# Delta rule's values convolved in token order on shifted copies instead of on turned tiles, and a changed head: one table load moved, two zero products added

### What does this kernel compute?

```python
def _causal_conv_silu(x, w):
    kw = w.shape[0]
    s = x.shape[1]
    xp = jnp.pad(x, ((0, 0), (kw - 1, 0), (0, 0)))
    y = sum(w[j].astype(jnp.float32) * xp[:, j:j + s] for j in range(kw))
    return jax.nn.silu(y)
...
    qkv = _causal_conv_silu(dn_qkv, dn_conv_w)
    dq, dk_, dv_ = jnp.split(qkv, 3, axis=-1)
    dq = _l2norm(_heads(dq, DN_HEADS))
    dk_ = _l2norm(_heads(dk_, DN_HEADS))
    dv_ = _heads(dv_, DN_HEADS)
...
    rhs = jnp.concatenate([vc * bc[..., None], kc * (bc * jnp.exp(gam))[..., None]], axis=-1)
    sol = lax.linalg.triangular_solve(lhs, rhs, left_side=True, lower=True, unit_diagonal=True)
```

### What does the change do?

The values are no longer turned. DMA writes three copies of the evicted values, shifted by one, two and three tokens along the partitions (the first rows of a copy are set to zero by POOL), and the four taps of the group's 512 channels as rows broadcast to all partitions. DVE multiplies the unshifted values by the last tap, POOL multiplies the three copies by the others, and DVE adds them one after another. The silu is as before; DVE then multiplies by beta in SBUF, in place. Keys and queries keep the turned convolution. In the head, ACT does a copy of one column ahead of its first scaled eviction, after the zeros of DVE, and PE gets another product of zeros of 512 columns after the first pair of transposes and one of 256 columns after the second.

```diff
+    def token_conv(g, slot):
+        put(slot - 2, "vrows", g)
+        put(slot, "kept", f"dv{g}")
+        put(slot + 1, "vshift", g)
+        put(slot + 2, "vtap", g, 0)
+        for z in range(1, CONV):
+            put(slot + 3 + z, "vtap", g, z)
+        put(slot + 8, "convsilu", f"dv{g}")
...
-        put(s + 36, "dv", g, 0), put(s + 36, "dv", g, 1)
+        put(s + 36, "dv", g)
...
             if key == "u1" and m == 0:
-                e.matmul(gemm[0][0][:, :], xfer[:, 0:P], xfer[:, 0:NC], start=True, stop=True)
+                for i in range(2):
+                    e.matmul(gemm[0][i][:, :], xfer[:, 0:P], xfer[:, 0:NC], start=True, stop=True)
+            if key == "u1" and m == 1:
+                e.matmul(gemm[0][0][:, 0:T], xfer[:, 0:P], xfer[:, 0:T], start=True, stop=True)
...
-        def dv(g, i):
-            w.wait_ge(*at("dve:convsilu", f"dv{g}"))
-            p, y = open_bank("dv", g, i), blk("y", f"dv{g}")
-            for h in range(HB):
-                m = turn(p[:, h * P:(h + 1) * P], y[:, h * T + i * P:h * T + (i + 1) * P])
-            m.then_inc(sem("pe:dv"))
...
             load(cst[:, P:4 * P], a["const_first"][:, P:4 * P], "dma:constants")
+            w.wait_ge(sem("dve:zeros"), 1)
+            copy(table_ready[:, :], xfer[:, 0:1])
...
+        def vrows(g):
+            c = 2 * DN_W + g * NC
+            for z in range(2):
+                load(claim("taps", g, z).rearrange("p (j n) -> p j n", j=2),
+                     a["dn_conv_w"][0, 2 * z:2 * z + 2, c:c + NC].unsqueeze(0).broadcast_to([P, 2, NC]), "dma:vrows")
+
+        def vshift(g):
+            v = by_tile(blk("raw", f"dv{g}"))
+            w.wait_ge(*at("act:kept", f"dv{g}"))
+            w.wait_ge(*at("dve:kept", f"dv{g}"))
+            for j in range(1, CONV):
+                S = by_tile(claim("shifted", g, j))
+                load(S[j:P], v[0:P - j], "dma:vshift")
+                load(S[0:j, 1], v[P - j:P, 0], "dma:vshift")
...
+        def vtap(g, z):
+            y = claim("y", f"dv{g}") if z == 0 else blk("y", f"dv{g}")
+            if z == 0:
+                w.wait_ge(*at("dma:vrows", g))
+                w.wait_ge(*at("act:kept", f"dv{g}"))
+                w.wait_ge(*at("dve:kept", f"dv{g}"))
+                tt(by_tile(y), by_tile(blk("raw", f"dv{g}")), over(tap_row(g, 0), 1, NT), ALU.mult).then_inc(sem("dve:vtap"))
+            else:
+                w.wait_ge(*at("dve:vtap", g, z - 1))
+                w.wait_ge(*at("pool:vtap", g, z))
+                tt(y, y, blk("shifted", g, z), ALU.add).then_inc(sem("dve:vtap"))
...
-        def dv(g, i):
-            bv, hb = claim("bv", g), stat(NT * HB, "hb", g)
-            w.wait_ge(*at("pe:dv", g, i))
-            tt(heads(bv, i), by_head(bank("dv", g, i)), over(hb[:, i * HB:(i + 1) * HB], 2, P), ALU.mult
-               ).then_inc(sem("dve:dv"))
+        def dv(g):
+            y, hb = units(blk("y", f"dv{g}")), stat(NT * HB, "hb", g)
+            w.wait_ge(*at("dve:convsilu", f"dv{g}"))
+            w.wait_ge(*at("dve:dss:ck", g))
+            tt(y, y, over(hb, 2, P), ALU.mult).then_inc(sem("dve:dv"))
...
+        first_rows_zero = {}
+
+        def vshift(g):
+            for j in range(1, CONV):
+                first_rows_zero[g, j] = w.mark(e.memset(claim("shifted", g, j)[0:j, 0:NC], 0.0))
+
+        def vtap(g, z):
+            if z == 0:
+                return
+            S = by_tile(blk("shifted", g, z))
+            w.wait_ge(*at("dma:vrows", g))
+            w.wait_ge(*at("dma:vshift", g))
+            w.wait_ge(w.own, first_rows_zero[g, z])
+            tt(S, S, over(tap_row(g, z), 1, NT), ALU.mult).then_inc(sem("pool:vtap"))
```

More of the change, by code:

```diff
@@ L247, in side_table @@
     for g in range(4):
-        for key in (f"dk{g}", f"dq{g}", f"dv{g}"):
+        for key in (f"dk{g}", f"dq{g}"):
             if key != "dk0":
                 kept_conv(key, END[key])
+        token_conv(g, END[f"dv{g}"])
         put(END[f"dz{g}"], "tanh", f"dz{g}")
@@ L379 @@
     "scalars": ("gate0", "gate1", "gate2", "fsum", "rel0", "rel1"),
-    "conv": ("convturn", "convtap", "convsilu"),
+    "conv": ("convturn", "convtap", "convsilu"), "vconv": ("vrows", "vshift", "vtap"),
     "delta": ("dnorm", "dss", "drhs", "ddecay", "dmask", "dsc", "dinv", "dT", "dX", "dY", "dv", "du0",
@@ L401 @@
 for _engine, _names in {
-        "pe": "cols0 cols xturn gate1 fsum rel1 convturn dnorm dsc dX dv du0 dbu du1 do dout chan mdec mscore "
+        "pe": "cols0 cols xturn gate1 fsum rel1 convturn dnorm dsc dX du0 dbu du1 do dout chan mdec mscore "
               "mturn mnum mout ggate2 gsum gscore gkend gstate go gout alog aturn apv fturn",
@@ L405 @@
                "ggabs ggexp ggln gkend gsq gout aexp aturn apv fturn",
-        "dve": "cols xturn kept silu gate0 gate2 fsum rel0 rel1 convtap convsilu dsc dT dX dv dbu do "
+        "dve": "cols xturn kept silu gate0 gate2 fsum rel0 rel1 vtap convtap convsilu dsc dT dX dv dbu do "
                "dgate mdec mm mden mgate mgated yb yhalf ya yres x1w gload ggate0 ggate2 ggate3 gscore ggated anorm res2 res4 fact "
                "fturn fweight",
-        "pool": "nscale dss drhs dmask donorm dgate mrhs msq gsq anorm tail"}.items():
+        "pool": "nscale vtap dss drhs dmask donorm dgate mrhs msq gsq anorm tail"}.items():
     for _name in _names.split():
@@ L414, in signals @@
 def signals(engine, name, args, part):
+    if name == "vtap" and engine == "pool":
+        return args[1] > 0
     if name == "apv" and engine == "act":
@@ L449, in block_table @@
             n = number_of(key) if key not in ("gq", "gk") else 0
-            last = {"dk": ("pe:convturn", key, 2), "dq": ("pe:convturn", key, 2), "dv": ("pe:convturn", key, 2),
+            last = {"dk": ("pe:convturn", key, 2), "dq": ("pe:convturn", key, 2),
                     "mv": ("pe:mnum", n), "gv": ("pe:go", n), "av": ("pe:apv", n, 3)}
-            live(("raw", key), ("kept", key), last.get(kind, ("pe:chan", key, 2)))
+            if kind == "dv":
+                live(("raw", key), ("kept", key), ("dve:vtap", n, 0), ("dma:vshift", n))
+                live(("y", key), ("vtap", n, 0), ("pe:du1", n))
+                for z in range(1, CONV):
+                    live(("shifted", n, z), ("vshift", n), ("dve:vtap", n, z))
+                for z in range(2):
+                    live(("taps", n, z), ("vrows", n), ("dve:vtap", n, 3))
+            else:
+                live(("raw", key), ("kept", key), last.get(kind, ("pe:chan", key, 2)))
+        if kind in ("dk", "dq"):
+            live(("y", key), ("convtap", key, 0), ("pe:dsc", n, 5))
         if kind in ("dk", "dq", "dv"):
-            live(("y", key), ("convtap", key, 0), ("pe:dv", n, 1) if kind == "dv" else ("pe:dsc", n, 5))
             live(("th", key), ("convsilu", key), ("dve:convsilu", key))
@@ L477, in block_table @@
         live(("X", g), ("dinv", g), ("pe:dY", g, 128))
-        live(("bv", g), ("dv", g, 0), ("pe:du1", g))
         live(("u", g), ("du0", g), ("pe:do", g, 1))
@@ L525, in bank_table @@
     same = {"cols0": "dve", "cols": "dve", "fsum": "dve", "rel1": "dve", "dnorm": "act", "dsc": "dve",
-            "dX": "dve", "dv": "dve", "du0": "act", "dbu": "dve", "du1": "act", "do": "dve", "dout": "act",
+            "dX": "dve", "du0": "act", "dbu": "dve", "du1": "act", "do": "dve", "dout": "act",
             "chan": "act", "mdec": "dve", "mturn": "act", "mout": "act", "gscore": "dve",
@@ L630, in _build @@
     minus_half = sb("minus_half", [P, 1])
+    table_ready = sb("table_ready", [P, 1])
     gemm = [[ctx.enter_context(nc.psum_tensor(f"gemm_{i}_{j}", [P, NC], F32)) for j in range(NT)] for i in range(2)]
@@ L668, in at @@
         return sem(signal), ORDINAL[(signal,) + args]
-    DMAS = {"dma:rel0": 32, "dma:rel1": 16, "dma:gload": 96, "dma:const2": 16,
+    DMAS = {"dma:vrows": 32, "dma:vshift": 96, "dma:rel0": 32, "dma:rel1": 16, "dma:gload": 96, "dma:const2": 16,
             "dma:cout": 16, "dma:cin": 16, "dma:nout": 128, "dma:nin": 64, "dma:unit": 16, "dma:tout": 64, "dma:tin": 64}
@@ L705, in heads, with tap_row @@
         return by_head(part(ap, i))
+    def tap_row(g, j):
+        r = CONV - 1 - j
+        return part(blk("taps", g, r // 2), r % 2)
     def by_tile(ap):
@@ L1085, in dY @@
             m.then_inc(sem("pe:dY"))
-        def dv(g, i):
-            w.wait_ge(*at("dve:convsilu", f"dv{g}"))
-            p, y = open_bank("dv", g, i), blk("y", f"dv{g}")
-            for h in range(HB):
-                m = turn(p[:, h * P:(h + 1) * P], y[:, h * T + i * P:h * T + (i + 1) * P])
-            m.then_inc(sem("pe:dv"))
         def apply_U(g, i, p):
-            U, bv = heads(blk("U", g), i), heads(blk("bv", g), i)
+            U, bv = heads(blk("U", g), i), heads(blk("y", f"dv{g}"), i)
             for h in range(HB):
@@ L1101, in du0 @@
             w.wait_ge(*at("dve:dY", g, P))
-            w.wait_ge(*at("dve:dv", g, 0))
+            w.wait_ge(*at("dve:dv", g))
```

(29 more changed lines are left out.)

### What does the profiler show before the change?

How to read it: one execution, slowest core, us unless ns; L and a number is a source line. 1 busy time by engine, 2 the same in 40 slices (tenths; PEclk the granted TensorE clock), 3 DMA queues, 4 the chain that set the end, 5 groups by cost and what they waited for, 6 DMA issues and landing times.

```text
span 2361.1 us, 28323 instructions
## 1 busy us (share of the span) xinstructions
PE 2345.2 (99%) x11364; PEld 1928.6 (82%) x11364; DVE 1431.4 (61%) x1708; ACT 1178.9 (50%) x1687; POOL 260.7 (11%) x344
## 2 busy tenths in 40 slices
PE   8999999999999999999999999999999999999998
PEld 7887888888888888888888778788888888888887
DVE  6665665575566555665865556476555455557775
ACT  6544454544445444555645455465444444445654
POOL 0053005305300530000000010000000000000000
PEclk9999999999999999999999999999999999999999
DMA  6565457546545754765675454466655665655554
GB/s 212 197 174 165 143 179 191 183 143 174 165 144 180 189 183 155 235 199 196 213 239 163 152 179 143 143 205 211 193 193 180 195 195 180 195 192 190 191 194 142
DMA packets 241425, 430.80 MB, mean 182 GB/s; under 512 B 32276, under 2 KB 36637, under 8 KB 241294
## 3 DMA queue, kind: packets, MB, share of 16 engines
q1 hardware_dynamic: 228240, 413.45, 54.7%
q10 hardware_dynamic: 13054, 15.54, 2.2%
HBM read 423.66 MB, written 5.29 MB: 182 GB/s over the span
## 4 chain that ended last, share of the span: by engine, by line
PE 96%; POOL 1%; issue 1%; ACT 1%; DMA 0%; DVE 0%; SPq 0%; ACTq 0%; POOLq 0%; DVEq 0%
PE gemm L1348 29%; PE gemm L1350 29%; PE gemm L1349 29%; PE side L943 3%; POOL arena L2325 1%; PE side L1038 1%; PE side L1271 1%; PE side L1286 0%; PE side L1310 0%; PE side L1097 0%; PE side L1240 0%; PE side L1042 0%; DVE weight_lo L1773 0%; DMA arena<-delta_blocks 0%; PE side L1154 0%
## 5 line engine op out<-in xcount | busy, mean ns | idle before, releaser
L1773 DVE TENSOR_TENSOR weight_lo<-weight_raw,weight_hi 128x1024 fp32r<-128x1024 f32 x776 | 964.6, 1247 | 734.2 <-ACT weight_hi L1376 732.3
L1376 ACT ACTIVATE weight_hi<-weight_raw 128x1024 fp32r<-128x1024 f32 x780 | 820.9, 1056 | 849.1 <-PE gemm L1350 815.2
L1348 PE MATMUL gemm<-weight_hi,x_hi 128*128 128x512 f32 x2368 | 938.3, 396 | 2.8 <-DVE weight_lo L1773 2.8
L1350 PE MATMUL gemm<-weight_hi,x_lo 128*128 128x512 f32 x2368 | 923.6, 390 | 0.0
L1349 PE MATMUL gemm<-weight_lo,x_hi 128*128 128x512 f32 x2368 | 922.6, 390 | 0.0
L1348 PEld LDWEIGHTS gemm<-weight_hi,x_hi 128*128 128x128 f32 x2368 | 445.0, 188 | 100.4 <-issue 8.6
L1350 PEld LDWEIGHTS gemm<-weight_hi,x_lo 128*128 128x128 f32 x2368 | 444.7, 188 | 94.2
L1349 PEld LDWEIGHTS gemm<-weight_lo,x_hi 128*128 128x128 f32 x2368 | 445.3, 188 | 88.9 <-issue 0.5
L1348 PE MATMUL gemm<-weight_hi,lhs_hi 128*128 128x512 f32 x736 | 287.1, 390 | 0.0
L1350 PE MATMUL gemm<-weight_hi,lhs_lo 128*128 128x512 f32 x736 | 286.4, 389 | 0.0
L1349 PE MATMUL gemm<-weight_lo,lhs_hi 128*128 128x512 f32 x736 | 286.3, 389 | 0.0
(11 more groups left out here) (197 smaller groups left out, 1016.6 us busy)
## 6 DMA issues: line engine op xcount, KB each, us to landing
weight_raw<-in_w_in_dram SPq DMA_DIRECT2D x206, 1024.0 KB, 5.1
weight_raw<-in_w_out_dram SPq DMA_DIRECT2D x48, 1024.0 KB, 5.1
weight_raw<-in_w_gate_dram SPq DMA_DIRECT2D x44, 1024.0 KB, 5.2
weight_raw<-in_w_up_dram SPq DMA_DIRECT2D x44, 1024.0 KB, 5.2
weight_raw<-in_w_down_dram SPq DMA_DIRECT2D x44, 1024.0 KB, 5.0
arena<-rel_line ACTq DMA_DIRECT2D x8, 384.0 KB, 5.7
weight_raw<-in_w_in_dram SPq DMA_DIRECT2D x4, 512.0 KB, 7.1
arena<-delta_blocks ACTq DMA_DIRECT2D x16, 128.0 KB, 5.3
```

The lines of the kernel that those rows point to most:

```text
L1348: e.matmul(pair[i][:, :], xh[:, s], wh, start=first, stop=False)
L1350: m = e.matmul(pair[i][:, :], xl[:, s], wh, start=False, stop=last)
L1376: return e.activation(o, i, ACT.Copy, scale=scale)
L1773: return e.tensor_tensor(o, x, y, op)
```

### What were the times without the change?

| what | value |
|---|---|
| median of 3 runs | 2363.2 us (2360.24 to 2363.79) |
| profiled execution | 2362.88 us, span 2361.1 us |
| PE busy | 2345.2 us, 99% |
| DVE, ACT, POOL busy | 1431.4 us (61%), 1178.9 us (50%), 260.7 us (11%) |
| chain that ended last | PE 96% |
| transposes of the helper (L943) | 646, 85.9 us busy |
| idle of PE ahead of its products, all by `weight_lo` | 2.8 us |
| granted TensorE clock, mean | 0.998 |

### What happened to the run time?

The kernel now needs 4.6% more time.

The changed kernel takes 2471.24 us (median of 4 runs, 2471.01 to 2471.67) against 2363.14 us before: a ratio of 1.046, 95% interval 1.0448 to 1.0473. It is slower by 108 us where 9 us less were forecast. The profiled execution has a span of 2469.2 us against 2361.1.

The account below looks back on a forecast made before the run. TensorE was taken to bound the kernel, busy 99% of the span; 7 us (transposes) + 1.0 (table load) + 1.2 (clock) = 9.2 us less, giving 2354 us, range 2349.5 to 2359.5, faster at 0.84.

Parts of the forecast that it names:

- The head: Before the first products: table load moved into ScalarE's idle start gives 1.0 us, zero products holding the clock 1.2 us.
- The transposes: In four groups the values are no longer turned twice: 64 of 646 TensorE transposes go, taken as 7 us less.
- What is added lies beside the path: Per group, added DMA, ScalarE issues and GpSimd multiplies cost TensorE nothing; splits about three slots (8 us) ahead hide VectorE's waits.
- The way to a slower kernel: Late copies or GpSimd multiplies over 5 us idle TensorE some 4 us per group, about 2370 us; slower given 0.05.

### Why was the prediction wrong?

The prediction was 2354 us, 9.2 us faster; the kernel takes 2471.24 us, a ratio of 1.046 (1.0448 to 1.0473). The main cause is the shifted copies, which land some 36 us after they are issued: without them, GpSimd multiplying the unshifted values, the changed kernel took 2360.4 us, 111 us less. Most of that is how their row counts divide among the DMA engines: with each copy cut into 112 rows and the rest the kernel took 2385.3 us, and with one row moved, 113 and 14 instead of 112 and 15 in the copy shifted by one token, 2455.1 us.

The weight products of two traces can be matched one by one. This table, worked out from the traces, gives the start of a product less its start in the kernel before, in us. A group is 4 of the 16 heads, and a slot is 12 products, some 2.7 us. Each trace is one execution, and the one of the kernel before took 2362.88 us, 1.3 us above the median of its 13 runs beside the kernel without copies, so a difference of 1 us means little here.

| product | change | copies cut at 112 | no copies |
|---|---|---|---|
| first of all | -0.90 | -0.71 | -1.16 |
| ahead of group 0's convolution of values | -2.43 | -1.66 | -2.90 |
| 8 slots later | +26.18 | +4.41 | -3.38 |
| ahead of group 1's | +25.41 | +3.24 | -5.55 |
| 8 slots later | +55.65 | +9.84 | -5.84 |
| ahead of group 2's | +54.79 | +8.63 | -7.05 |
| 8 slots later | +81.70 | +15.96 | -0.76 |
| ahead of group 3's | +80.88 | +15.29 | -1.56 |
| 8 slots later | +109.05 | +23.16 | -2.18 |
| last | +108.20 | +22.33 | -3.05 |

Point by point:

- **The head, forecast at 2.2 us** (table load moved ahead, products of zeros holding the clock). Right: 2.4 us in the changed kernel. The first product starts at 9.55 instead of 10.45 us, and the six slow steps of the first half are gone: from 12 to 15 us the granted clock is 1.00 (2.4 GHz) where it was 0.50 (1.2 GHz), after TensorE was busy 3.93 us from 5 to 9 us instead of 2.47. The same head shows 1.7 and 2.9 us in the other two columns; no run has the head alone.
- **The transposes, forecast at 7 us for 8 batches of 8.** Right: from 8 slots behind a group's convolution to the next group's, one batch is gone, and there the changed kernel gains 0.77, 0.86, 0.82 and 0.85 us, 6.6 us for eight such batches. Without the copies seven batches show 6.4 us (-2.90 to -7.05 and -0.76 to -3.05), though that includes other shifts.
- **"What is added lies beside the path", with VectorE's splits of the weights some 8 us ahead of TensorE to hide it.** This step failed. The DMAs were sized by their bytes (put at 3.5 MB a group; the trace has 2.6 MB, three copies and two loads of taps), not by when they land. In the changed kernel GpSimd began 34 to 38 us after the first copy of a group was issued; VectorE waits for GpSimd in the same order in which it splits weights, so each of four groups cost TensorE 27 to 30 us (+28.6, +30.2, +26.9, +28.2 in the table). In group 0 24.8 us of that are idle time, and the rest is mostly slow products, since the clock falls when TensorE stands:

```profile
110.00:115.00 5.00, 0.00 (x0) 0.00 (x0) 1.21 (x2) 2.29 (x3) 0.00 (x0) 0.50 0.23 85
115.00:120.00 5.00, 4.93 (x14) 3.93 (x15) 3.43 (x4) 1.74 (x3) 0.00 (x0) 0.63 0.33 93
120.00:125.00 5.00, 5.00 (x24) 3.97 (x22) 0.00 (x0) 1.99 (x2) 0.00 (x0) 1.00 0.41 154
```

These are stretches of the changed kernel in group 0: busy us and count of PE, PEld, DVE, ACT and POOL, then the granted clock, the DMA share and GB/s. After a stretch without any product the granted clock is 0.50 (1.2 GHz), 14 products fit where 24 fit at full clock.

- **The way to a slower kernel was named, and mis-sized.** Late copies were to cost some 4 us of idle TensorE in each group, 2370 us in all; it was 23.6 to 25.5 us in each. A copy of 127 rows (508 KB) got no price of its own. From 114 to 118 us in group 0, when no weights moved, the copies moved 25 GB/s, about a sixteenth of the 328 to 430 GB/s of slices with the DMA engines near full. The Trainium skill (DMA: Bandwidth & Descriptors, section "Why a DMA increments its semaphore by 16 and not by 1") says that a DMA is spread over the largest number of engines up to 16 that divides the slowest dimension of both sides, and names 127 partitions as a case of one engine. The traces agree: besides the rate of a sixteenth, going from 112 rows (7 times 16) to 113 (a prime) cost 69.8 us, and cutting the 127-row copy alone gave back 70.4 us. By the same rule, as an estimate, 126 rows go over 14 engines and 125 over 5; leaving those two whole cost 15.5 us against cutting all three.

Two more things were tried on how the loss arises. With the 127-row copy issued last, ScalarE was no longer held by the issue behind it (12.79 us in the change), but the kernel took 2475.5 us: TensorE's two stalls of group 0 merged into one of 28.6 us. So ScalarE's hold cost nothing beyond what the late landing costs anyway. And with the copies cut at 112, GpSimd's multiplies and VectorE's adds placed 8 us later still took 2381.1 us: VectorE's wait for GpSimd went in group 0, but TensorE's wait for splits fell only from 23.1 to 19.7 us over the kernel.

The 25 us between copies cut at 112 rows (2385.3) and none (2360.4) are not explained to the end. The traces show smaller holds that use up the same lead: nine issues on ScalarE (4.5 us idle in group 0), DMA engines full from 92 to 104 us in group 0, weights that land late (ScalarE waits 33.3 us for them over the kernel, 20.2 without copies and 21.8 before), and VectorE slowed beside GpSimd's multiplies. The last alone costs little as long as the lead lasts: without copies it brought one stall of 4.6 us in four groups, +6.3 us with the slow clock behind it and the batch gained there. That one stall takes most of the gain of the head and the transposes, which even without copies was not to be measured (2360.4 against 2361.6 us). How the 25 us divide between issues, DMA load and GpSimd is open.

### What carries over to other kernels?

Size an added DMA by its landing, and its landing by how its row count divides: a shift by one row makes 127 rows of 128, and cutting them into 112 and 15 gave back 70 of the 108 us lost here, in four uses. Before calling work "beside the path", ask which engine will wait for it in its own order, and what stands behind that wait: here VectorE's splits, so a lead of three slots was the whole allowance for issue, landing, GpSimd's products and VectorE's slower steps together.

### What did the runs show of the hardware?

- An issue on ScalarE's queue right behind the 127-row copy took 11.6 to 12.8 us in the four groups, behind a 113-row copy 8.1 to 10.8 us, and 0.9 to 1.5 us behind a 112-row one.
- A VectorE operation on two SBUF operands is held up while GpSimd multiplies: an add or split of 1.2 us took 3.3 us beside multiplies of 2.4 to 3.3 us, and two splits took 10.76 us beside four in a row. The Trainium skill (SBUF — State Buffer, section "SBUF: two separate sides") describes a port pair that VectorE and GpSimd share and that is held for a whole instruction; these rows agree.
